# Moving the value quads and the page order in the second phase of a hybrid decoder step

**Profiler page.** How to read it: one execution, slowest core, us unless ns; L and a number is a source line. 1 busy time by engine, 2 the same in 40 slices (tenths; PEclk the granted TensorE clock), 3 DMA queues, 4 the chain that set the end, 5 groups by cost and what they waited for, 6 DMA issues and landing times.

```text
span 2279.3 us, 30198 instructions
## 1 busy us (share of the span) xinstructions
PE 2039.0 (89%) x8954; PEld 1056.7 (46%) x8954; DVE 1647.4 (72%) x3478; ACT 503.4 (22%) x1248; POOL 199.6 (9%) x390
## 2 busy tenths in 40 slices
PE   6899899988899889687879998999999998999974
PEld 3445445544444445344445554455445554555340
DVE  2588777776777777577578877888688878888531
ACT  1233233433343334233101110111101111011100
POOL 0000121211111111110200000000000000000000
PEclk9999999999999999798979999999999999999966
DMA  6254455634443343543455553555355544555353
GB/s 216 98 163 159 158 195 187 195 138 143 154 143 121 120 134 122 188 176 113 157 166 170 172 167 129 172 171 180 102 190 168 173 162 136 178 164 171 112 177 117
DMA packets 167798, 356.42 MB, mean 156 GB/s; under 512 B 21040, under 2 KB 25920, under 8 KB 167648
## 3 DMA queue, kind: packets, MB, share of 16 engines
q1 hardware_dynamic: 136144, 248.80, 33.2%
q0 software_dynamic: 31504, 105.80, 13.8%
HBM read 322.52 MB, written 32.00 MB: 156 GB/s over the span
## 4 chain that ended last, share of the span: by engine, by line
PE 37%; DVE 9%; DMA 3%; SPq 2%; issue 2%; ACT 0%; DVEq 0%; ACTq 0%
PE PS L729 17%; PE PS L809 8%; PE PS L841 4%; PE PD L500 2%; DVE Kt L1306 2%; DVE sc L1311 2%; DMA Kt<-in_cache_k_dram 2%; DMA Vt<-in_cache_v_dram 1%; SPq L2025 1%; SPq L2018 1%; PE PO L861 1%; PE PO L862 1%; PE PS L867 1%; PE PS L914 1%; PE PT L743 1%
## 5 line engine op out<-in xcount | busy, mean ns | idle before, releaser
L399 PE MATMUL PT<-W,xT 128*128 128x512 f32 x960 | 436.2, 602 | 1.2 <-ACT xT L969 1.1
L1306 DVE TENSOR_TENSOR Kt<-Kt,qb 128x1024 f32<-128x1024 f32 x256 | 311.9, 1218 | 38.6 <-DMA Kt<-in_cache_k_dram 38.1
L1311 DVE TENSOR_REDUCE sc<-Kt 128x16 f32<-128x1024 f32 x256 | 312.2, 1219 | 8.0
L399 PEld LDWEIGHTS PT<-W,xT 128*128 128x128 f32 x960 | 178.7, 194 | 194.6 <-issue 192.6
L729 PE MATMUL PS<-W,xbuf 128*128 128x512 f32 (+1 forms) x576 | 263.0, 611 | 0.8 <-DVE oX L1607 0.8
L809 PE MATMUL PS<-region 128*128 128x512 f32 (+1 forms) x544 | 247.4, 599 | 0.8 <-ACT region L1184 0.8
L729 PE MATMUL PS<-W,xT 128*128 128x512 f32 x512 | 222.4, 592 | 0.0
L1006 ACT ACTIVATE Pr<-PS,negm 128x512 f32<-128x512 f32 (+7 forms) x192 | 165.3, 865 | 162.4 <-DVE negm L1325 144.7
L500 PE MATMUL PD<-Vt,pst 128*8 128x512 f32 x960 | 133.6, 629 | 60.2 <-DMA Vt<-in_cache_v_dram 60.2
L729 PEld LDWEIGHTS PS<-W,xbuf 128*128 128x128 f32 (+1 forms) x576 | 104.2, 186 | 140.5 <-issue 139.0
L444 PE MATMUL PS<-region,Q 64*128 64x512 f32 (+3 forms) x640 | 162.1, 621 | 0.0
(11 more groups left out here) (355 smaller groups left out, 2257.9 us busy)
## 6 DMA issues: line engine op xcount, KB each, us to landing
Kt<-in_cache_k_dram SPq DMA_DIRECT2D x512, 256.0 KB, 3.5
Vt<-in_cache_v_dram SPq DMA_DIRECT2D x288, 256.0 KB, 3.5
Vt<-in_cache_v_dram POOLq DMA_DIRECT2D x192, 256.0 KB, 4.3
W<-in_w_in_dram SPq DMA_DIRECT2D x4, 2048.0 KB, 19.0
xT_scratch<-xT POOLq DMA_DIRECT2D x16, 512.0 KB, 6.4
W<-in_w_in_dram POOLq DMA_DIRECT2D x4, 2048.0 KB, 9.7
Kt<-in_cache_v_dram SPq DMA_DIRECT2D x32, 256.0 KB, 4.6
region<-in_x_prompt_dram POOLq DMA_DIRECT2D x16, 448.0 KB, 4.0
```

The lines of the kernel that those rows point to most:

```text
L399: mm = pe.matmul(Pj, xT[:, c, :], W[:, b, c, :], start=(c == 0), stop=(c == DC - 1))
L1306: link(ve.tensor_tensor(kp, kp, qb[:, :].unsqueeze(1).to_broadcast([P, 2, G]), ALU.mult))
L1311: ve.tensor_reduce(sc[:, g % 2, bass.ds(r16, 2), :].rearrange("p a c -> p (a c)"), kp.rearrange("p a (c d) -> p (a c) d", d=64), X, ALU.ad ...
```

**Old kernel.**

| | before |
|---|---|
| time, median of 3 runs | 2284.1 us (2284.08 to 2286.9) |
| the profiled execution | 2280.88 us, span 2279.3 us |
| TensorE busy (matmul) | 2039.0 us, 89% |
| VectorE busy | 1647.4 us, 72% |
| ScalarE, GpSimd busy | 503.4 us, 199.6 us |
| DMA, whole span | 356.42 MB, 156 GB/s |
| second phase, 1080 to 2100 us: TensorE, VectorE busy | 963.87 and 805.19 of 1020.00 us |
| there, DMA | share 0.50, 163 GB/s |
| there, TensorE waits: level matmuls (L841) for VectorE (L1747) | 15.5 us in 11 and 6.2 us in 6 |
| there, value quads (L500) for pages | 14.9 us in 5 |

**Reference program.**

```python
k_past = cache_k[l][page_table].reshape(n_seq, n_pages * PAGE_SIZE, N_ATT_HEADS, 2 * ATT_HEAD_DIM)
v_past = cache_v[l][page_table].reshape(n_seq, n_pages * PAGE_SIZE, N_ATT_HEADS, 2 * ATT_HEAD_DIM)
...
s = einsum('bqhcd,bkhcd->bhcqk', q, k) * scale
p = softmax(where(mask, s, -inf))
o = einsum('bhqk,bkhv->bqhv', p[:, :, 0] - lam * p[:, :, 1], v)
...
S_t = diag(f_t) S_{t-1} + (1 - f_t) i_t^T        # the recurrence, per head
o_t = S_t^T q_t
...
h = h + concat(y_rec, y_att) @ w_out
```

**Patch.** In tiles that don't open a sequence, value quad 0 goes from behind projection 3 to behind projection 1, quad 2 from level 1 to behind projection 3, quad 4 from level 4 to level 1 and quad 6 from level 7 to level 5. In opening tiles quad 0 stays where it was, quad 2 goes behind projection 2, quad 4 to level 2 and quad 6 to level 5. SyncE's list follows with a new order, and opening tiles get an order of their own. The place of the turned input in the list stays 10.

```diff
-ORDER_B = "K0 V0 V1 K1 K2 K3 K4 K5 V2 V3 K6 V4 V5 K7 V6 V7".split()
+ORDER_B = "K0 V0 V1 K1 K2 V2 V3 K3 K4 K5 V4 V5 K6 K7 V6 V7".split()
+ORDER_B_OPEN = "K0 V0 V1 K1 K2 K3 K4 V2 V3 K5 V4 V5 K6 V6 V7 K7".split()
...
                 if t % 4 == 0:
                     opening_front(n, g)
                 else:
-                    project(n, (1, 0))
+                    project(n, (1,))
+                    value_quad(it, 0, g)
+                    project(n, (0,))
                     pe.wait_ge(s_upd, after(t + 0, ONE_ON))
                     project(n, (3,))
-                    value_quad(it, 0, g)
+                    value_quad(it, 2, g)
                 qk_transposes(n)
                 project(n, (2,))
+                if t % 4 == 0:
+                    value_quad(it, 2, g)
...
-                    if l in (1, 4, 7):
-                        value_quad(it, {1: 2, 4: 4, 7: 6}[l], g)
+                    if l == (2 if t % 4 == 0 else 1):
+                        value_quad(it, 4, g)
+                    elif l == 5:
+                        value_quad(it, 6, g)
...
             for t in range(NT):
-                slots(t + NT, ORDER_B, lambda: turned_x(t + 2) if t + 2 <= NT else None, 10)
+                slots(t + NT, ORDER_B if t % 4 else ORDER_B_OPEN, lambda: turned_x(t + 2) if t + 2 <= NT else None, 10)
```

**After the run.** Change in run time: +6.0%.

| | before | after |
|---|---|---|
| time, median | 2285.1 us (4 runs, 2284.08 to 2286.9) | 2420.83 us (4 runs, 2418.31 to 2427.91) |
| ratio after to before | | 1.0599 (95% interval 1.0578 to 1.0621) |
| profiled execution | 2280.88 us, span 2279.3 us | 2423.21 us, span 2421.6 us |
| TensorE, VectorE busy | 2039.0, 1647.4 us | 2087.8, 1646.4 us |
| a common tile, mean of 12 | 59.1 us | 69.1 us |

The change costs 136 us. A tile is measured here from the first matmul of its predecessor's state update (L867 before, L874 after) to that of its own; common tiles open no sequence. They account for 12 x 10.0 = 120 us. Code that stood at line 1306 before stands at 1313 after, and so on.

What follows compares the result with a forecast made beforehand. TensorE was taken as the bound where the change acts. Each common tile was to take 2.3 to 6.2 us more, taken as 3.2, or 38 us for 12, opening tiles zero: 2322 us, between 2290 and 2350.

Steps and rivals of the forecast that it cites:

- The turned input's place in the list: SyncE's list: keeping place 10, where V4 replaces K6, the turned input holds back V4, V5 and then K6.
- How late K6 is: SyncE's queue, common tile: K6 issued 2.9 us later, 1.04 from the later last projection and 1.89 from issuing V4 and V5.
- the forecast's upper bound: Common tile: V4 and V5 ahead of K6 cost up to 5.8 us, so K6 lands up to 6.8 us later.
- Bytes: V4 and V5 ahead of K6: if bytes count, their 1 MB costs up to 5.8 us instead of 1.89.
- The quads' own new places: Common tile: one quad fewer behind level 2 gives 1.04 us back; no quad hiding the levels' end costs 0.4 us.
- The opening tiles: Four opening tiles: quad 2 waits for pages before the levels instead of 2.89 us after level 1; taken as zero.
- The way to the other side: V4 and V5 cost K6 nothing, opening page waits and about half a microsecond per common tile go: 2267 us; faster 0.15.

**Why the direction was right and the size wrong.**

**The main cause.** SyncE issues the page loads in one fixed order. Before the change only the turned input of a later tile stood between the wait for the tile's last projection and the key pages K6, which VectorE needs at level 1 of the tile's eight levels. The new order also puts a read of eight page numbers into SyncE's registers (5.1 us) and the value slots V4 and V5 there. In the common tile looked at (tile 7) VectorE's products of K6 then begin 12.9 us after that wait ends instead of 5.8 us, and V4 and V5 come too late for the value quad (four pages) that now stands at level 1. In the common tiles, putting the wait back behind V4 and V5 brought the time from 2421 to 2364 us; moving the read besides to where SyncE idles (below: the queue mended) brought it to 2315 us; giving the opening tiles their old order back as well, to 2301 us, against 2285 before. So 106 of the 136 us are the queue's in the common tiles, 14 the opening tiles', and 16 are left.

In one common tile (tile 7), by TensorE's timeline, us:

| kernel | state update to level 0 | level 0 to level 2 | level 2 to the next state update | sum |
|---|---|---|---|---|
| before | 30.36 | 9.29 | 20.25 | 59.90 |
| before, read moved ahead of K6 | 30.36 | 12.34 | 22.35 | 65.05 |
| changed | 31.54 | 16.35 | 21.60 | 69.49 |
| changed, wait behind V4 and V5 | 31.54 | 12.62 | 21.51 | 65.67 |
| the same, read in idle time, opening tiles old | 31.54 | 8.71 | 19.84 | 60.09 |

**The turned input's place in the list** was forecast to hold back V4, V5 and K6, because it stayed at 10 while the list around it changed. That is borne out: moving it to just ahead of K6, in the common tiles alone, gave 57 us back.

**How late K6 is** is the step that failed. It was forecast that "K6 is thus issued 1.04 + 1.89 = 2.9 us later": the last projection's delay by one quad, and four issues. The first term held (1.18 us in tile 7). Counted from the turned input, which moves with that projection, K6 was issued 7.0 us later (7.5 against 0.54), where the forecast had 1.89. Its products began 7.1 us later by the same count, past even the 5.8 us that the forecast's upper bound had there, and the common tile grew by 10.0 us where 3.2 was forecast: 82 of the 99 us by which the forecast fell short. The sum left out the read of the page numbers, 5.1 us without an issue. It had been in the trace before the change, in the 5.7 us between K6 and V4, where it looked like a wait for the buffer: the read ended at about 1584.0, the buffer was busy until 1584.55 and V4 went out at 1584.77. The old kernel with nothing changed but that read, moved ahead of K6, took 2349.8 us, 62.5 us more. The Trainium skill, "Runtime: NRT & Kernel Launch", section "Instruction fetch mechanics", puts a load from memory into a sequencer's register at about 200 ns each. By that, eight would be an estimated 1.6 us. Here the measurement decides: in that run the read took a load of the table's address of 1.54 us, a load from the table of 0.89 us, and 2.3 us more until the last register operation.

**Bytes** were forecast to add up to 3.9 us on top of the issue. In tile 7 of the changed kernel they added nothing: the products of K6 began 5.36 us after its issue, against 5.27 before. Averaged over the eleven common tiles that load a turned input, this way took 5.4 us against 4.5. It took 3.4 us in the old kernel with the read moved ahead of K6, where nothing had been issued for 5 us, and 6.8 us with the turned input put back ahead of K6, where V4, V5 and the turned input had just been issued. So bytes count by what was issued just before. With the turned input left ahead of V4 and only the read moved ahead of the wait, K6 was issued 4.7 us earlier than in the changed kernel but took 6.9 us, so its products began only 3.2 us earlier, and the time fell by only 32 us (to 2388.7 us).

**The quads' own new places** were forecast to give one quad's time back behind level 2 and to lose 0.4 us at the end of the levels. The loss was measured at 0.45 us, a wait that the old kernel's quad at level 7 hid; the 0.4 rested on no row, so its closeness is luck. With the queue mended and the opening tiles old, both stretches from level 0 on became shorter in tile 7, 8.71 and 19.84 us against 9.29 and 20.25, but the front became 1.18 us longer, since two quads stand there instead of one. Over all twelve common tiles the front is 1.18 us longer too, level 0 to level 2 takes 8.77 us against 8.42, and only 0.28 us comes back behind level 2. So the quads' new places gain nothing of themselves: that kernel is at 2301 us, ratio 1.0071 (1.0049 to 1.0092).

**The clock** was not in the forecast. In tile 7 of the changed kernel a stop of 4.65 us was followed by a quad of 1.89 us instead of 1.04, and a second stop of 2.64 us by 6.1 us at a granted clock of 0.71: eight matmuls of 1.13 us took 2.05 and eight of 3.60 us took 4.48, so 1.8 us more behind level 2 in this tile. The Trainium skill, "TensorE: Matmul & The Clock Gate", section "What's actually happening", calls the slow clock the default that activity lifts, with 1.2 and 2.4 GHz as the two levels. The trace agrees: in the old kernel with the read moved, the granted clock was 0.50 over the 4.3 us behind a stop of 4.93 us, with TensorE busy again, and then 1.00.

**The opening tiles** were forecast at zero. They cost 14 us with the queue mended in the common tiles and 21 us with the wait put back but the read still in its place. The wait for quad 2's pages did not go; it moved ahead of the levels and grew, from 2.89 to 5.89 us in tile 8, and the eight matmuls of level 0 behind it took 2.08 us instead of 1.05.

**The way to the other side**, in which V4 and V5 cost K6 nothing, did not come about even with the queue mended: 2301 us, with the opening tiles old, where it gave 2267.

What stays open: 16 us remain with the queue mended and the opening tiles old. The common tile is 1.2 us longer there on average (60.3 against 59.1), 12 x 1.2 = 15 us, as much as the extra quad in front adds. It also ends the last projection, and so the wait ahead of K6, 1.2 us later. That this quad in front is the cause was not tested by a run, nor why only 0.28 us came back behind level 2.

**What to carry to other kernels.**

When a list of issues is reordered, move the things tied to a place in it as well: count what now stands ahead of each load, and what that waits for. An issuing queue also does work that moves no bytes, such as reading page numbers; a gap between two issues that ends with a buffer's release may hide such work, and it appears once the order changes. Put it where the queue waits anyway.

**What the runs showed of the hardware.**

- Reading eight page numbers from memory into SyncE's registers kept its queue from issuing for about 5.1 us: a load of the table's address and a load from the table, of 0.9 to 1.7 us each, then eight register operations of 0.147 us spread over about 2 us.
- Stops of TensorE of 4.65 and 2.64 us close together, or one of 4.93 us, were followed by a lower granted clock (0.71 over 6.1 us, 0.50 over 4.3 us); behind single stops of 1.88 and 0.78 us the next matmuls kept their time of 1.13 us. The length of a stop alone did not decide it: with the queue mended and the opening tiles old, one of 1.90 us was followed by a granted clock of 0.76 over 7.1 us, and with only the wait put back and the opening tiles old, one of 3.54 us by 1.00 over 8.8 us.
- The time from the issue of a pair of key pages (two of 256 KB) to its first use grew with what the same queue had issued just before, on average over eleven tiles: 3.4 us with nothing for 5 us, 4.5 us right behind the turned input (512 KB), 5.4 us right behind four value pages, 6.8 us right behind four value pages and the turned input.
